# V and z projected together: 256 columns for each stationary token block

### What is the reference?

```python
proj = h @ w_in
qa, ka, va, za, q_idx, k_idx, w_idx, qb, kb, vb, zb = jnp.split(proj, COL_SPLITS, axis=-1)
...
ya = _dsa_attention(qa, ka, va, q_idx, k_idx, w_idx, _alibi_slopes(N_HEADS_A))
yb = _moba_attention(qb, kb, vb, _alibi_slopes(N_HEADS_B))
ya = ya.reshape(B, L, D_A) * jax.nn.silu(za)
yb = yb.reshape(B, L, D_B) * jax.nn.silu(zb)
y = jnp.concatenate([ya, yb], axis=-1) @ w_out
return x + gate[:, None, :] * y
```

### What does the change do?

The weights of V and z lie next to one another in SBUF and are streamed together: for each stationary block of 128 tokens one matmul of 256 columns writes 128 columns of V and 128 of z. The eight groups of V and z become eight groups `w0` to `w7` of two token blocks, each with both. Each group has its own `Z` step: three activations over 256 columns on ScalarE (a strided view of the bank), and on VectorE the copy of V, which now waits for the first Exp, and the product for z. A bank of these groups is released by the product. The staging of the new V weights moves from group 13 to group 15.

```diff
-GROUPS = ("q0", "q1", "q2", "q3", "k0", "k1", "k2", "k3", "z0", "z1", "v0", "v1", "v2", "v3", "z2", "z3")
+GROUPS = ("q0", "q1", "q2", "q3", "k0", "k1", "k2", "k3", "w0", "w1", "w2", "w3", "w4", "w5", "w6", "w7")
...
-        if g[0] == "z":
+        if g[0] == "w":
             yield 0.0, ("Z", int(g[1]))
-        if m in (3, 7, 13, 15):
-            yield 0.0, ("W", (3, 7, 13, 15).index(m))
+        if m in (3, 7):
+            yield 0.0, ("W", m // 4)
+        if m == 15:
+            yield 0.0, ("W", 2)
+            yield 0.0, ("W", 3)
...
+        Wvz = W_t[:, 4096:8192].rearrange("p (r a n) -> p a r n", r=2, a=16)
...
-            last = (p - 1, (3, 7, 13, 15)[i]) if p else (("ki", 3), ("wi", 15), ("qi", 6, 3), ("qi", 7, 3))[i]
+            last = (p - 1, (3, 7, 15, 15)[i]) if p else (("ki", 3), ("wi", 15), ("qi", 6, 3), ("qi", 7, 3))[i]
...
-            if g == "z":
+            if g == "w":
                 return v_proj.at("z", pp, i)
-            if g == "v":
-                return v_proj.at("v", pp, i)
...
                     elif s[0] == "Z":
-                        tc = s[1]
-                        m = GROUPS.index("z%d" % tc)
-                        e.wait_ge(*t_proj.at(p, m))
-                        e.wait_ge(*(v_proj.at("z", p, tc - 1) if tc else v_norm.at(p, 7)))
-                        e.activation(out=sd, in_=PS[BANK[p, m]], func=AF.Exp, scale=-1.0).then_inc(*a_proj.up("exp", p, tc))
-                        e.wait_ge(*a_proj.at("exp", p, tc))
-                        e.activation(out=sd, in_=sd, func=AF.Ln, bias=1.0).then_inc(*a_proj.up("ln", p, tc))
-                        e.wait_ge(*a_proj.at("ln", p, tc))
-                        e.activation(out=sd, in_=sd, func=AF.Exp, scale=-1.0).then_inc(*a_proj.up("z", p, tc))
+                        g = s[1]
+                        z = PS[BANK[p, 8 + g]].rearrange("p (b n) -> p b n", b=2)[:, :, 128:256]
+                        sig = sd[:, 0:256].rearrange("p (b n) -> p b n", b=2)
+                        e.wait_ge(*t_proj.at(p, 8 + g))
+                        e.wait_ge(*(v_proj.at("z", p, g - 1) if g else v_norm.at(p, 7)))
+                        e.activation(out=sig, in_=z, func=AF.Exp, scale=-1.0).then_inc(*a_proj.up("exp", p, g))
+                        e.wait_ge(*a_proj.at("exp", p, g))
+                        e.activation(out=sig, in_=sig, func=AF.Ln, bias=1.0).then_inc(*a_proj.up("ln", p, g))
+                        e.wait_ge(*a_proj.at("ln", p, g))
+                        e.activation(out=sig, in_=sig, func=AF.Exp, scale=-1.0).then_inc(*a_proj.up("z", p, g))
...
-                    elif s[0] == "H" and s[2] == 1 and GROUPS[s[1]][0] == "v":
-                        m = s[1]
-                        g = int(GROUPS[m][1])
-                        e.wait_ge(*t_proj.at(p, m))
-                        if g == 0 and p >= 2:
+                    elif s[0] == "Z":
+                        g = s[1]
+                        vz = PS[BANK[p, 8 + g]].rearrange("p (b n) -> p b n", b=2)
+                        e.wait_ge(*a_proj.at("exp", p, g))
+                        if p >= 2:
                             e.wait_ge(*t_pv.at(p - 2, 39))
-                        e.tensor_copy(out=Vv[par][:, 4 * g:4 * g + 4, 0:128],
-                                      in_=PS[BANK[p, m]].rearrange("p (b n) -> p b n", b=4)).then_inc(*v_proj.up("v", p, g))
-                    elif s[0] == "Z":
-                        tc = s[1]
-                        e.wait_ge(*a_proj.at("z", p, tc))
+                        e.tensor_copy(out=Vv[par][:, 2 * g:2 * g + 2, 0:128], in_=vz[:, :, 0:128]).then_inc(*v_proj.up("v", p, g))
+                        e.wait_ge(*a_proj.at("z", p, g))
                         if p >= 2:
                             e.wait_ge(*v_y.at(p - 2, 3, 1))
-                        e.tensor_tensor(out=szt[par][:, tc * 512:(tc + 1) * 512], in0=PS[BANK[p, GROUPS.index("z%d" % tc)]], in1=sd,
-                                        op=ALU.mult).then_inc(*v_proj.up("z", p, tc))
+                        e.tensor_tensor(out=szt[par][:, g * 256:(g + 1) * 256].rearrange("p (b n) -> p b n", b=2), in0=vz[:, :, 128:256],
+                                        in1=sd[:, 0:256].rearrange("p (b n) -> p b n", b=2), op=ALU.mult).then_inc(*v_proj.up("z", p, g))
...
-                        r = "qkvz".index(g)
+                        r = "qkw".index(g)
                         bank = PS[BANK[p, m]]
                         if hf == 0:
                             e.wait_ge(*released(p, m))
                             if i == 0:
-                                e.wait_ge(*p_cast.at(9 + 4 * p + r, 1))
-                        if g in "vz":
-                            for b in (2 * hf, 2 * hf + 1):
-                                tb = 4 * i + b
-                                for dh in range(16):
-                                    ins = e.matmul(out=bank[:, b * 128:(b + 1) * 128], lhsT=hT[:, dh, tb * 128:(tb + 1) * 128], rhs=W[r][:, dh, :],
-                                                   start=(dh == 0), stop=(dh == 15))
+                                e.wait_ge(*p_cast.at(9 + 4 * p + (3 if g == "w" else r), 1))
+                        if g == "w":
+                            tb = 2 * i + hf
+                            for dh in range(16):
+                                ins = e.matmul(out=bank[:, hf * 256:(hf + 1) * 256].rearrange("p (r n) -> p r n", r=2), lhsT=hT[:, dh, tb * 128:(tb + 1) * 128],
+                                               rhs=Wvz[:, dh], start=(dh == 0), stop=(dh == 15))
```

More of the change, by code:

```diff
@@ L679, in act @@
                         if m == 0 and p:
-                            e.wait_ge(*v_proj.at("z", p - 1, 3))
+                            e.wait_ge(*v_proj.at("z", p - 1, 7))
                         rsqrt(PS[n % 3], 128.0, (p, m - 1) if m else (None if p else ("ki", 3)), a_ring.up(n))
@@ L1126, in pe @@
                         if k == 0:
-                            e.wait_ge(*v_proj.at("v", a, 3))
+                            e.wait_ge(*v_proj.at("v", a, 7))
                             e.wait_ge(*p_const.at("vones"))
```

### Where does the old version spend its time?

One profiled execution on the slowest core, in us unless ns is written; L12 is line 12 of the kernel. 1 busy time (PEld: TensorE's weight loads), 2 busy tenths in 40 slices (PEclk: granted clock), 3 DMA queues, 4 the chain that ended last, 5 costly groups with the idle time before them and its releaser, 6 DMA issues.

```text
span 2307.6 us, 51883 instructions; the slowest of 8 cores (2293.7 to 2307.6 us)
## 1 busy us (share of the span) xinstructions
PE 1984.5 (86%) x17441; PEld 1259.2 (55%) x17692; DVE 1176.7 (51%) x2337; ACT 1247.8 (54%) x2708; POOL 259.5 (11%) x217
## 2 busy tenths in 40 slices
PE   0068979888989989999999989899999999859999
PEld 0045445556464655657474657567667767734444
DVE  5665022354546645465656656656655654571121
ACT  0146127586877767676767655767755665540000
POOL 0011110001001010000001010110111010042330
PEclk9979989999999999999999999999999999959999
DMA  9984432112112011210212021433333120057784
GB/s 277 332 254 134 124 81 53 47 42 47 33 36 51 25 45 47 47 47 26 50 42 47 24 61 43 113 106 89 111 106 88 38 74 20 24 160 192 210 227 137
DMA packets 252239, 214.08 MB, mean 93 GB/s; under 512 B 27345, under 2 KB 216145, under 8 KB 249937
## 3 DMA queue, kind: packets, MB, share of 16 engines
q1 hardware_dynamic: 238162, 189.77, 30.7%
q10 hardware_dynamic: 13824, 20.98, 2.5%
HBM read 185.55 MB, written 25.17 MB: 91 GB/s over the span
## 4 chain that ended last, share of the span: by engine, by line
PE 70%; ACT 10%; issue 8%; DVE 5%; DMA 4%; SPq 2%; ACTq 1%; POOL 0%; another core or an unknown queue 0%; DVEq 0%; POOLq 0%
PE ps L1087 17%; PE ps L1091 16%; PE ps L1206 9%; PE ps L1145 5%; PE ps L1135 5%; PE ps L1026 4%; PE ps L1156 4%; PE ps L1105 4%; ACT P L663 4%; DMA hT<-w_ada 2%; PE ps L1114 2%; ACT M L701 1%; DVE P L911 1%; DMA stg<-w_out 1%; DVE RP L775 1%
## 5 line engine op out<-in xcount | busy, mean ns | idle before, releaser
L663 ACT ACTIVATE P<-ps,small 128x128 bf16<-128x128 f32 (+2 forms) x1088 | 454.5, 479 | 254.5 <-PE ps L1105 104.9
L1087 PE MATMUL ps<-W,hT 128*128 128x128 bf16 x8192 | 498.1, 220 | 0.0
L1091 PE MATMUL ps<-hT,W 128*128 128x512 bf16 x2000 | 481.7, 385 | 7.8 <-ACT P L663 4.6
L1087 PEld LDWEIGHTS ps<-W,hT 128*128 128x128 bf16 x8192 | 473.9, 98 | 19.4 <-issue 3.2
L701 ACT ACTIVATE M<-ps 128x512 bf16<-128x512 f32 (+3 forms) x640 | 319.6, 537 | 152.7 <-PE ps L1145 123.1
L532 POOL CAST W<-stg 128x1024 bf16<-128x1024 f32 (+1 forms) x150 | 172.1, 1174 | 1636.3 <-PE ps L1087 755.6
L1091 PEld LDWEIGHTS ps<-hT,W 128*128 128x128 bf16 x2048 | 196.7, 99 | 220.4 <-issue 14.8
L1135 PE MATMUL ps<-RP,P 128*128 128x129 bf16 x2176 | 234.4, 225 | 67.6 <-DVE P L911 45.3
L943 DVE TENSOR_SCALAR_CACHE_REDUCE M<-RI,small 128x384 uint8<-128x384 f32 (+7 forms) x196 | 282.3, 1472 | 0.2
L911 DVE TENSOR_TENSOR P<-P,mask 128x512 bf16<-128x512 bf16 (+1 forms) x320 | 217.7, 697 | 102.5 <-ACT P L663 99.8
L1135 PEld LDWEIGHTS ps<-RP,P 128*128 128x128 bf16 x2176 | 167.4, 100 | 163.3 <-issue 94.1
(11 more groups left out here) (120 smaller groups left out, 1976.6 us busy)
## 6 DMA issues: line engine op xcount, KB each, us to landing
stg<-w_in SPq DMA_DIRECT2D x144, 512.0 KB, 5.2
hT<-w_ada SPq DMA_DIRECT2D x32, 1024.0 KB, 24.1
M<-w_ada SPq DMA_DIRECT2D x64, 256.0 KB, 3.1
stg<-w_out SPq DMA_DIRECT2D x32, 512.0 KB, 7.0
M<-x SPq DMA_DIRECT2D x64, 256.0 KB, 5.0
out<-mask ACTq DMA_DIRECT2D x64, 256.0 KB, 5.1
RI<-x SPq DMA_DIRECT2D x10, 1024.0 KB, 19.7
mask<-x SPq DMA_DIRECT2D x4, 1024.0 KB, 10.0
```

What stands on the lines that cost most here:

```text
L663: ins = e.activation(out=Pt[k % 4][:, lo:hi], in_=PS[n % 3][:, lo:hi], func=AF.Exp, bias=biasc[:, bcol:bcol + 1], scale=1.0)
L1087: ins = e.matmul(out=bank[:, b * 128:(b + 1) * 128], lhsT=hT[:, dh, tb * 128:(tb + 1) * 128], rhs=W[r][:, dh, :], start=(dh == 0), stop=(d ...
L1091: ins = e.matmul(out=bank, lhsT=W[r][:, dh, :], rhs=hT[:, dh, i * 512:(i + 1) * 512], start=(dh == 0), stop=(dh == 15))
```

### What were the times without the change?

| quantity | value |
|---|---|
| time, median of 3 runs | 2306.3 us (2304.78 to 2351.22) |
| the profiled execution: its own time | 2309.18 us |
| the profiled execution: span of the slowest core | 2307.6 us |
| span by core | 2293.7 to 2307.6 us |
| mean granted TensorE clock by core | 0.972 to 0.974 |
| busy share: PE, PEld, DVE, ACT, POOL | 86%, 55%, 51%, 54%, 11% |
| chain of waits by engine: PE, ACT, issue, DVE, DMA | 70%, 10%, 8%, 5%, 4% |
| chain of waits by line: V and z matmuls, q and k matmuls | 17%, 16% |
| V and z matmuls: busy, idle just before them | 498.1 us, 0.0 us |

### What was predicted before the run?

The prediction took TensorE to bound the stretch where the projections run; 2306 us before, less 8 for the merged matmuls, plus 3 for the other engines, gave 2301 us, range 2283 to 2326.

### What happened to the run time?

New time over old: 0.9967, so close to no change.

The kernel with the change takes 2299.3 us (median), against 2305.5 us for the kernel before on the same chip; the ratio is 0.9967, with a 95% interval of 0.9955 to 0.9979, so the change saves 4.8 to 10.4 us. Ratios compare undisturbed executions only; a median over all executions can lie higher, and where the two differ the ratio counts.

The account below looks back on a forecast made before the run.

Parts of the forecast that it names:

- The first term: V and z matmuls on TensorE: 256 merged blocks give back 0 to 13 us in all, some 8 us on the chain.
- the reading of a block: 32 weight loads and 128-column matmuls take 1.78 us, sixteen of 256 columns 1.73 to 1.78: 0 to 0.05 us saved per block.
- The second term: ScalarE gains some 35 us over 16 units, VectorE about 1 us per unit; 3 us charged to the time.
- most of this is hidden: Added ScalarE and VectorE time: mostly hidden, both engines being near half busy and VectorE idle before z products; 3 us charged.
- The bank release: V and z banks: freed only after the whole SiLU chain, about 2 us against two blocks of 1.78 us.
- The strongest way to the slower side: SiLU chains on ScalarE ahead of attention exponentials: 0.4 us wait for each of 128, about 2352 us; slower by over 2%: 0.05.

### Why was the prediction right, and which two terms were too small?

The forecast was 2301 us within 2283 to 2326, as 2306 - 8 + 3. The kernel took 2299.3 us, a ratio of 0.9967 (0.9955 to 0.9979). The main cause of the gain is the merged stream: a matmul costs a little beyond its columns, and half of 8192 of them went. With only the 128-column matmuls put back into the changed kernel, it took 2314.9 us: by the ratios 17 us more than with the change (13 to 21, an estimate from the intervals) and 9.5 us more than before (6 to 13). So the sign was right for the right reason, but both terms were too small, the first by some 30 to 50% (8 us against 11 to 17), the second by two thirds (3 us against 9.5). That their errors made up for each other, so that the time came out within 2 us of the forecast, is luck.

The first term, the stream: 0 to 13 us were forecast, 8 us on the path. A 128-column matmul took 56.1 ns from start to start and a 256-column one 109.4, so 11.2 us of stream went (8192 x 56.1 ns less 4096 x 109.4 ns), and the 16 projecting passes with the 128-column matmuls put back were 13.5 us longer. Some 10 us of that are the matmuls at the upper of TensorE's two clock levels (1.2 and 2.4 GHz; 55.8 and 109.2 ns), and some 3 us go with the granted clock, which was 0.988 in place of 0.992 in passes 0 to 8. The step that mis-sized it was the reading of a block: 0 to 0.05 us each, taken near the middle at 8 us in all, where the 256 blocks gave back 0.044 us each. The effect showed elsewhere too: with q and k cut from 512 to 128 columns the changed kernel took 13 us more, for 6144 matmuls more, 16.7 us of stream. The Trainium skill, page "TensorE: Matmul & The Clock Gate", section "Wait — 56ns, not 53.3ns?", gives the start-to-start time of back-to-back matmuls at 2.4 GHz as the columns divided by the clock plus about 2.5 ns; for 128, 256 and 512 columns that would be an estimated 55.8, 109.2 and 215.8 ns. The trace agrees: means of 56.1 and 109.4, which hold some time at the lower level, and a median of 216 for 512.

The second term, the other engines: ScalarE's added time was forecast at 35 us and measured at 37 (118.8 to 155.9 us for the SiLU), VectorE's at 1 us per unit and measured at 1.2 (88.3 to 108.1 us over 16 units). The durations were right; the step that failed was "most of this is hidden", because both engines are near half busy. The share of busy time is a mean over stages. In passes 0 to 8, in all but the last of which ScalarE also runs the index scores, TensorE waits for it: with Ln and the second Exp left out, the changed kernel lost 32.7 us in those passes and 0.1 us in the later ones, and 27 us of that was TensorE's idle time that ScalarE ended (82.5 to 55.4 us). And the regrouping with 128-column matmuls cost 9.5 us in place of 3. In the traces 7.0 us of it lie in the passes: 4.0 us in passes 0 to 8, where idle time that ScalarE ended grew by 4.6 us (77.1 to 81.7), 3.5 us in pass 9 and 3.2 us in passes 10 to 12, less 3.7 us in the last three.

Pass 9's part had not been thought of at all: the diff moves the staging of V from group 13 to group 15, so two slabs go out one behind the other in SyncE's queue, ahead of the gate's first weights. VectorE waits for those in order (12.0 us in place of 5.7, means over the cores), and the mask products that TensorE needs wait behind it. Nor had TensorE's clock been thought of: while TensorE stood there it fell to the lower level, so pass 9 ran at 0.962 of the full clock with the change, 0.985 before. With the gate's steps set later in the changed kernel, pass 9 ran at 1.000 and fell from 89.3 to 81.8 us, and the kernel took 2289.6 us.

The bank release was forecast as harmless, and it was: nothing ended idle time before the merged matmuls, which show 0.0 us of it in 4096. The strongest way to the slower side, 0.4 us for each of 128 chains or 2352 us, did not come, but it was no fancy: in the kernel before, with each SiLU of 512 columns run as two dependent chains of 256 back to back, the same number of activations cost 36 us (ratio 1.0154). Of 24 us that they added to ScalarE in passes 0 to 8, 21 came back as idle time of TensorE, but of 28 us that the regrouping added only 5. In that kernel ScalarE is held 2.72 us in one piece; in the change it is held 1.40 us at a time, less than one block of 16 merged matmuls on TensorE (1.75 us). That this is why the change escaped is argued from these lengths and was not tested by itself: the chains of the change are also spread over eight places of a pass in place of four.

The later passes turn on VectorE. With the regrouping, TensorE's idle time for the mask products grew from 8.3 to 11.1 us in passes 10 to 12, where its clock also went from 1.000 to 0.995 (some 1.3 us, an estimate), and it fell from 6.9 to 3.0 us in the last three. Why VectorE comes later in the one and earlier in the other is open. Open is also why the first V and z matmul starts about 4 us earlier, at 379.3 against 383.6 us (means over the cores), although the change doesn't touch the code ahead of the passes. That start may be part of what the merged matmuls are worth beyond the 13.5 us of the passes; the intervals are too wide to tell.

### What carries over to other kernels?

Merging two matmuls of 128 columns that share a stationary block saves about 3 ns for each pair, which is worth it only by the thousand and only if the consumers of both halves can follow. Before calling an engine hidden, look at it by stage: an engine that is half busy over the kernel can set the pace for half of it. Read the granted clock by stage too: here a wait of TensorE was followed by matmuls at the lower level, so that it cost more than its length. In a chain of dependent activations count how long the engine is held in one piece; halves that are interleaved held it for less time (1.27 us against 1.40), although there were twice as many.

### What did the runs show that was not expected?

Twice the activations took less time. In the changed kernel with each SiLU cut into two interleaved halves of 128 columns, the two lasted 1.27 us together, against 1.40 us for one chain of 256, and the kernel took 2290.9 us in place of 2299.3; a single activation of 128 columns took 0.28 to 0.30 us, but two of them that don't depend on each other took 0.45 to 0.51 us. The Trainium skill, page "ScalarE: Activation LUTs", section "What ACT_TABLE_LOAD costs", gives an activation with immediate scale and bias 186 ns beyond 0.833 ns per column, and says that back-to-back ones overlap by about 93 ns. That is an estimated 293 ns for 128 columns and 399 for 256; the trace shows 301 and 417 for Ln, and pairs that overlap by about 90 ns (2 x 301 - 510). Steps that depend on each other got no such overlap here: in the changed kernel the next step began 0.09 us after the end of the one before (1604.32 to 1604.41 us).

In all five traces with 256-column V and z matmuls the first of them started at 378.7 to 380.8 us, and in the three with 128 columns at 382.6 to 383.6 (means over the cores). The difference is there already at the first q weight load (329.8 to 331.0 against 333.5 to 334.5 us), ahead of which the code is the same. No run here tells why.
